# A row of c given by the host, gate rows stored through GpSimd's queue, and five row sums in two attention units

### What is the reference?

```python
mod_lat = silu(c) @ w_ada + b_ada            # (B, 6*2048)
sh_m, sc_m, g_m, sh_f, sc_f, g_f = split(mod_lat, 6)
hx = rmsnorm(x, norm_mix) * (1 + sc_m) + sh_m
pool, q, k, v = split(hx @ w_in)             # 1024, 1024, 256, 256
attn = softmax(rope(norm(q)) @ [k_ctx, rope(norm(k))].T) @ [v_ctx, v]   # 8 heads, 2 kv heads
x = x + g_m * (concat(pool_mixer(pool), attn) @ w_out)
hf = rmsnorm(x, norm_ffn) * (1 + sc_f) + sh_f
x = x + g_f * ((silu(hf @ w_gate) * (hf @ w_up)) @ w_down)
out = rmsnorm(x, final_norm)
```

### Which lines change?

The host gives each core its row of c as an input of its own. It is spread over the partitions by one load, one projection tile earlier than before, and passed through silu on ScalarE in SBUF as the last projection tile is issued; the silu of the 128x16 columns of c and their store to DRAM at the start are gone. The store and the read of the two gate rows go on GpSimd's queue. The row sums are counted in order, with three in each odd unit (steps 2, 4, 7) and two in each even one, so that the last is in unit 25 (counted from 0).

```diff
-    crow_d = nc.dram_tensor("crow", [D], F32, kind="Internal").ap()
+    crow_d = din("crow", [D])
...
-        s.op("act", lambda e: e.activation(out=cc[:, 0, :], in_=cc[:, 0, :], func=AF.Silu), reads=["cc"], writes=["cc"])
...
-        s.dma("sp", crow_d.rearrange("(b p) -> p b", p=128), cc[:, 0, :], "g_cr", reads=["cc"], writes=["crow"], slow=True)
...
-                    s.dma("sp", grow_d[gi].rearrange("(b p) -> p b", p=128), mv, "g_gr", reads=[("mfp", q)], writes=[("grow", gi)], slow=True)
-                    s.dma("sp", GB.ap[:, gi, :], grow_d[gi].partition_broadcast(128), "g_sm%d" % gi, reads=[("grow", gi)], writes=[GB.k(gi)])
+                    s.dma("pool", grow_d[gi].rearrange("(b p) -> p b", p=128), mv, "g_gr", reads=[("mfp", q)], writes=[("grow", gi)], slow=True)
+                    s.dma("pool", GB.ap[:, gi, :], grow_d[gi].partition_broadcast(128), "g_gb", reads=[("grow", gi)], writes=[GB.k(gi)])
...
+        wn = {"i": 0}
...
-            if 0 <= si < len(steps) and steps[si][1] in (2, 4):
-                wt_sum(2 * steps[si][0] + (steps[si][1] == 4))
+            if 0 <= si < len(steps) and steps[si][1] in ((2, 4, 7) if steps[si][0] % 2 else (2, 4)) and wn["i"] < 64:
+                wt_sum(wn["i"])
+                wn["i"] += 1
...
-                if n == NI - 6:
-                    s.dma("sp", crow.ap, crow_d.partition_broadcast(128), "g_sm0", reads=["crow"], writes=[crow.k()])
+                if n == NI - 7:
+                    s.dma("sp", crow.ap, crow_d.partition_broadcast(128), "g_sm0", writes=[crow.k()])
                     for blk in range(3):
                         wt_load(blk)
+                if n == NI - 1:
+                    s.op("act", lambda e: e.activation(out=crow.ap, in_=crow.ap, func=AF.Silu), reads=[crow.k()], writes=[crow.k()])
...
+        m["crow"] = np.ascontiguousarray(c[b])
```

### What did one profiled run look like?

How to read it: one execution, slowest core, us unless ns; L and a number is a source line. 1 busy time by engine, 2 the same in 40 slices (tenths; PEclk the granted TensorE clock), 3 DMA queues, 4 the chain that set the end, 5 groups by cost and what they waited for, 6 DMA issues and landing times.

```text
span 2957.8 us, 39882 instructions; the slowest of 8 cores (2940.7 to 2957.8 us)
## 1 busy us (share of the span) xinstructions
PE 2749.7 (93%) x15444; PEld 1351.2 (46%) x15444; DVE 1061.1 (36%) x1689; ACT 719.8 (24%) x1233; POOL 146.8 (5%) x271
## 2 busy tenths in 40 slices
PE   2789999899888999999999999698999999999995
PEld 2344446567434444444444444244444444444442
DVE  2227676577342024124115115441042132133136
ACT  3223668688325000000000013033000000000012
POOL 1001320000000000000000000000000000000000
PEclk7799999999998999999999999799999999999997
DMA  9992126667553343343443343943444343434443
GB/s 198 195 181 44 30 88 217 190 222 229 148 123 57 71 79 73 72 82 71 83 82 68 72 88 68 263 72 57 84 80 72 72 90 63 83 73 77 73 86 134
DMA packets 46266, 311.29 MB, mean 105 GB/s; under 512 B 11264, under 2 KB 11520, under 8 KB 11776
## 3 DMA queue, kind: packets, MB, share of 16 engines
q0 software_dynamic: 24624, 203.60, 36.4%
q1 hardware_dynamic: 21456, 105.14, 10.7%
HBM read 475.58 MB, written 16.80 MB: 166 GB/s over the span
## 4 chain that ended last, share of the span: by engine, by line
PE 86%; DMA 8%; DVE 2%; ACT 1%; issue 1%; another core or an unknown queue 0%; POOL 0%; SPq 0%; DVEq 0%; ACTq 0%; POOLq 0%
PE ps L881 41%; PE ps L934 21%; PE ps L408 9%; PE ps L837 5%; PE ps L705 4%; PE ps L691 4%; DMA arena<-x 2%; DMA out<-arena 2%; DMA arena<-win 1%; DMA grow<-arena 1%; ACT arena L362 1%; DVE arena L941 1%; DMA arena<-wgu 1%; PE ps L377 1%; PE ps L666 1%
## 5 line engine op out<-in xcount | busy, mean ns | idle before, releaser
L881 PE MATMUL ps<-arena 128*128 128x512 bf16 x5632 | 1224.8, 381 | 15.2 <-DMA arena<-wgu 6.7
L881 PEld LDWEIGHTS ps<-arena 128*128 128x128 bf16 x5632 | 552.4, 98 | 685.4 <-issue 26.4
L934 PE MATMUL ps<-arena 128*128 128x512 bf16 x2816 | 609.1, 379 | 0.0
L886 DVE TENSOR_TENSOR arena<-ps,arena 128x512 bf16<-128x512 f32 x176 | 121.7, 692 | 1096.4 <-PE ps L881 1088.0
L885 ACT ACTIVATE arena<-ps 128x512 f32<-128x512 f32 x176 | 105.1, 597 | 1549.2 <-PE ps L881 1549.2
L934 PEld LDWEIGHTS ps<-arena 128*128 128x128 bf16 x2816 | 275.6, 98 | 332.2
L817 DVE TENSOR_TENSOR arena<-ps,arena 128x512 f32<-128x512 f32 x320 | 221.2, 691 | 310.2 <-PE ps L934 232.8
L408 PE MATMUL ps<-arena 128*128 128x512 bf16 x1312 | 300.8, 387 | 5.8 <-DVE arena L394 5.8
L694 ACT ACTIVATE arena<-ps 128x1024 bf16<-128x1024 f32 x288 | 277.2, 1021 | 57.7 <-PE ps L691 50.6
L837 PE MATMUL ps<-arena 128*128 128x512 bf16 x1024 | 242.7, 401 | 42.4 <-DVE arena L817 33.8
L818 DVE TENSOR_TENSOR arena<-arena 128x512 f32<-128x512 f32 x320 | 221.7, 693 | 105.6 <-DMA arena<-x 73.2
(11 more groups left out here) (80 smaller groups left out, 944.9 us busy)
## 6 DMA issues: line engine op xcount, KB each, us to landing
arena<-wgu POOLq DMA_DIRECT2D x88, 1024.0 KB, 8.3
arena<-wadat SPq DMA_DIRECT2D x64, 1024.0 KB, 5.9
arena<-wd POOLq DMA_DIRECT2D x32, 1408.0 KB, 10.9
arena<-x POOLq DMA_DIRECT2D x16, 1024.0 KB, 19.5
arena<-wada POOLq DMA_DIRECT2D x8, 2048.0 KB, 32.3
arena<-wo POOLq DMA_DIRECT2D x16, 1024.0 KB, 8.5
arena<-x SPq DMA_DIRECT2D x16, 1024.0 KB, 9.6
out<-arena SPq DMA_DIRECT2D x16, 1024.0 KB, 5.4
```

The lines of the kernel that those rows point to most:

```text
L881: s.op("pe", [lambda e, kc=kc, g_=g_, b=b: e.matmul(bank(b), lhsT=w4[:, g_, kc, :], rhs=cat_ap(kc, *cr), start=(kc == 0), stop=(kc == 15)) ...
L886: s.op("dve", lambda e: e.tensor_tensor(out=actT.ap[:, fl, ar[0]:ar[1]], in0=bank(ub_), in1=sgb.ap, op=ALU.mult), reads=[ps(ub_), sgb.k()] ...
L934: s.op("pe", [lambda e, fl=fl, t=t, w3=w3: e.matmul(bank(t), lhsT=actT.ap[:, fl, t * 128:(t + 1) * 128], rhs=w3[:, fl, :], start=(fl == 0) ...
```

### What were the times without the change?

| | us |
|---|---|
| time, median of 3 runs | 2958.45 (2954.36 to 2960.19) |
| the profiled execution's own time | 2959.38 |
| its span (slowest core) | 2957.8 |
| PE busy | 2749.7 (93%) |
| VectorE busy | 1061.1 (36%) |
| ScalarE busy | 719.8 (24%) |
| GpSimd busy | 146.8 (5%) |
| 64 row sums of 128x2048 on VectorE | 146.0, 2283 ns each |
| load of one block for them, median to landing | 5.9 |
| the store of silu(c) at the start, to landing | 117.3 |

### What was expected?

The prediction took PE to bound the attention stage, with two stops behind gate stores. Its terms, 18 + 5 + 3 - 3 - 12, made 11 us less, 2947 us; it forecast 2946 us, range 2930 to 2960.

### What happened to the run time?

Change in run time: -0.39%.

The changed kernel takes 2947.51 us in the median, against 2959.37 us for the kernel before in the same runs: ratio 0.9961, 95% interval 0.9949 to 0.9974. (The medians are over all executions; the ratio is that of the executions in which no die was held at a lower clock, here and in all that follows.)

What follows compares the result with a forecast made beforehand.

Steps and rivals of the forecast that it cites:

- the store that left the start: Start: the row of c no longer has a scattered store that took 117.3 us to land; perhaps 3 us gained.
- Both stops go: After sums 16 and 64: gates on GpSimd's queue and sums some six units earlier end both PE stops, about 18 us.
- 9.1 us of waits: Output projection, at the second stop: x comes late and the projection waits 9.1 us in all for its evictions.
- 5 us for the clock: After the two stops: PE spent 5 us more at a lower clock, to be gained too; an estimate.
- The third sum: Odd attention units, before the reciprocal: PE waits about 1 us longer in each of 12, 12 us given back.
- the row that gave 1.35 us of idle time: VectorE after its pool eviction ended at 515.4: 1.35 us idle, so a sum of 2.28 us does not fit.
- The silu: End of the projection stage on ScalarE: silu of 128x2048 adds about 3 us with its table switches.
- five sums in two units outrunning the weight rows: Attention, way to fail: VectorE waits 1 us more in each of 26 units, 2972 us; no chance given.

### Why was the prediction right, and where it was not?

The forecast was a gain of 11 to 13 us, and the kernel gained 12 (2959.37 to 2947.51 us). The total is right by luck, because errors cancel; three terms of the sum were wrong.

**The main cause of the gain is the store that left the start.** The forecast gave it 3 us. The start is bound by loads (DMA share 0.97 and 1.00 in its first 120 us before), and the store of silu(c) put 2048 pieces of 4 bytes between them. The start became 13.3 us shorter. With such a store, which nothing reads, put back alone into the changed kernel, the start was 11.5 us longer again and the whole kernel came to the time of the kernel before, ratio 1.0004 (0.9994 to 1.0014). So the rest of the change, all of it together, gained nothing that these runs can tell. The forecast had the right mechanism and a size 10 us too small: it saw the store land after 117.3 us and had no row for what its pieces took from the loads beside it. The DMA issues of the first 130 us show that: the large loads of w_ada landed after 61.2 us (median of four) in the kernel before and after 49.9 in the changed one. The kernel before:

```profile
arena<-wada POOLq DMA_DIRECT2D x4, 2048.0 KB, 61.2
...
crow<-arena SPq DMA_DIRECT2D x1, 8.0 KB, 117.3
```

**"Both stops go" failed.** In the kernel before PE stops twice: in attention behind the store of the first gate, after sum 16, and in the output projection behind that of the second, after sum 64. The forecast read the two stops as an order of queues: SyncE's queue waits for a gate's store, so weight rows and x come late, and on GpSimd's queue nothing would wait. The runs show that the scattered store itself stops attention, whichever queue issues it. With the gates on GpSimd's queue the first stop stayed, and the second, whose sums now end six units earlier, came to stand inside attention, with PE stopped for 3.4 to 10.45 us on six of the eight cores. With the queue move alone taken back, attention was 352.9 us against 350.1 and the whole ratio 0.9981 against 0.9961, intervals overlapping. With the move kept and each store cut into 128 pieces of 64 bytes in place of 2048 of 4, both stops went, attention fell to 325.1 us and the kernel to 2919.37 us. So the stops that the move was to take away cost the changed kernel about 25 us of attention, and 0.8% of its time (ratios 0.9884 and 0.9961 to the kernel before).

Three kinds of wait make up a stop. The first is in the waits: a block of weight rows that is loaded during the first store lands late (median 22.8 us around it, 6.3 over the whole kernel).

The second is called "remote" in the waits: ScalarE or VectorE waits for PE's signal, and that comes late. At the first stop of core 7 ScalarE stood until 510.91 us; six groups of PE's instructions whose records end from 504.72 to 506.93 us raised PE's semaphore only from 510.28 to 511.40. The ends of matmuls in a trace are modelled, so whether PE itself stood or only its signals came late stays open.

The third has no line in the kernel. At the second stop PE stands still in the middle of a group of matmuls, where nothing has to be waited for: on core 7 three of eight ran at 719.62 us and the other five at 730.40. The packets of the trace give a likely reason. Instructions come by DMA too, and on each of the six cores where PE stood like this it went on 0.5 to 1.5 us after a packet of 16 KiB with instructions had landed. On four of them that packet took 6.8 to 13.9 us (median over core 7's whole kernel 0.9); on the other two it took 1.4 us and came late, when the store had landed some 9 us before and the gate's read was under way. On one of the two cores without such a stop a packet took 5.5 us, so a slow one need not stop PE. In the DMA view of core 7, one packet took 1.8% of 16 engines for 24 us around the changed kernel's second store, some 6.9 us, while with 64-byte pieces three packets took 0.7% of 16 engines for 32 us, 1.2 us each. The changed kernel from 706 to 730 us, then the one with 64-byte pieces from 680 to 712 us (packets, MB, share of the 16 engines):

```profile
q8 instruction: 1, 0.02, 1.8%
```

```profile
q8 instruction: 3, 0.05, 0.7%
```

That PE stood because its next instructions had not come is inferred from this; no view records such a wait. The Trainium skill, "Runtime: NRT & Kernel Launch", section "Instruction fetch mechanics", says that the sequencers refill their instructions in blocks of 16 KiB over a DMA queue of their own and that this is mostly hidden. The trace agrees on the size (126 packets, 2.06 MB on queue q8), and with 64-byte pieces no core shows such a stop of PE over 2.5 us in attention; if the inference holds, a scattered store takes the hiding away, with PE stopped for up to 10.45 us.

**The output projection gained 18.9 us, where the forecast had 9.1 us of waits and a part of its 5 us for the clock.** The mechanism was right: x no longer comes late. But the cause is that the last sum is done six units earlier, so that x is loaded during attention, and not the queue: with the gates back on SyncE's queue this stage still took 127.1 us, against 143.4 before. On core 7 the eight loads of x were issued from 780.9 us and landed by 830.5 in the kernel before, after attention's end at 768.5; in the changed one they are issued from 704.3 us. What the stage gained there adds up: 9.1 us of waits for evictions have gone, the waits for the weights of the output projection went from 6.5 to 2.0 us, and PE's busy time fell from 123.8 to 118.0 us for the same matmuls: 9.1 + 4.5 + 5.8 = 19.4 us, against 19.3 measured on this core. The 5.8 us are the clock's part, about what the forecast had for both stops. The kernel before, the two stretches of the waits with the lowered clock and then the whole stage:

```profile
785.00:805.00 20.00, 15.68 (x67) 6.69 (x66) 1.99 (x3) 0.72 (x2) 0.53 (x1) 0.90 0.97 225
805.00:825.00 20.00, 13.13 (x42) 4.60 (x40) 5.17 (x8) 2.89 (x8) 0.00 (x0) 0.76 0.92 272
768.51:913.99 145.48, 123.77 (x581) 55.86 (x582) 49.60 (x87) 38.27 (x82) 4.22 (x8) 0.93 0.55 123
```

and the whole stage of the kernel after:

```profile
778.53:904.67 126.14, 118.03 (x581) 55.37 (x582) 50.12 (x87) 38.41 (x82) 4.23 (x8) 0.97 0.42 88
```

**The third sum costs 5.7 us, not 12.** In each odd unit of attention a third sum now stands on VectorE before the reciprocal that frees the output banks; the forecast was that this delays PE by 1 us in each of 12 units. From reciprocal to reciprocal an odd unit takes 10.23 us with the third sum and 9.76 us without; the even units, which have two sums in both kernels, take 9.93 to 10.00 us in both. Units without sums (26 to 30 in the changed kernel, but for the one that holds the second stop) keep these two paces. So it is 0.47 us, twelve times. The direction was right; the row that gave 1.35 us of idle time came from the unit in which sum 16 ends, where VectorE has one more instruction (the bias of the gate). An ordinary odd unit of the kernel before has 1.65 us:

```profile
477.28 0.18 DVE L711 RECIPROCAL arena<-ps 128x4 f32<-128x4 f32 x1 [1.65 <-PE ps L705]
```

Of the 2.20 us that a sum holds VectorE, that leaves 0.55.

**The silu was right.** For the silu of the row of c, which now ends the projection on ScalarE, 3 us were forecast and 3.5 us measured between the last projection matmul and the first exp. ScalarE shows it in three parts, the silu between two table loads:

```profile
411.46 1.28 ACT L758 ACT_TABLE_LOAD   x1
412.76 1.91 ACT L758 ACTIVATE arena<-arena 128x2048 f32<-128x2048 f32 x1
...
416.02 1.28 ACT L567 ACT_TABLE_LOAD   x1 [0.38 <-DVE arena L565]
```

4.47 us in all; that the other 1 us fell into ScalarE's slack is inferred. The way in which the forecast saw itself fail, five sums in two units outrunning the weight rows, did not come about: with the stores in 64-byte pieces, and the same five sums, VectorE did not wait for a block on core 7, and on no core more than 2.3 us in all.

Summed over stages: -13.3 for the start, +3.5 for the silu, +14.3 in attention, -18.9 in the output projection, together -14.4 in the medians of the cores; the slowest core sets the time, which fell by 12. On core 7, attention's +17.6 us is 5.7 for the third sums and about 12 more of stops, 29 us in place of 17, as the units' excess over their usual pace.

### What carries over to other kernels?

A DMA of single elements is priced by its pieces, not by its bytes, and others pay: here loads that share the DMA engines, and engines that stop while it is under way. Before moving such a transfer to an idle queue, ask what it slows down from there; fewer, longer pieces took away here what another queue did not. And when a total comes out right, add it up by stage: here four terms of 3 to 19 us with both signs gave 12.

### What did the runs show of the hardware?

- 8 KB to DRAM in 2048 pieces of 4 bytes took 13.45 and 17.47 us on SyncE's queue in the kernel before, 24 us on GpSimd's during attention (both on core 7; over the eight cores, from the store's start to the read behind it, 13 to 23 and 17 to 26 us), and 114 to 117 us beside the loads of the start. In 128 pieces of 64 bytes GpSimd waited 5.6 us for the first one.
- Beside such a store, or the read behind it, PE can stop inside a group of matmuls, for 3.4 to 10.45 us on six cores of the changed kernel, and it went on 0.5 to 1.5 us after a packet of instructions had landed. On four of the cores that packet took 6.8 to 13.9 us, where the median is 0.9. That the packet is the cause is inferred.
- Beside such a store PE's semaphore can rise late: by up to 5.6 us after the recorded end of the instruction at the first stop of the changed kernel on core 7. Why is open.
- The Trainium skill, "DMA: Bandwidth & Descriptors", section "Queues, rings and completion order", says that each DMA engine takes turns between its queues packet by packet. Slower loads and instruction packets on other queues fit that, but no run here shows the turns themselves.
